# Earlier loads of the context's rows, and another place for a copy between the maxima of an attention step

## The diff under test

The waits and the two loads of the context move up from behind the MLP to ScalarE's queue behind the seventh tile's squares, ahead of the modulation's loads. In the second attention VectorE copies the turned even block after the first of the two maxima of a step and not after the second.

```diff
@@ def modulation(c), ScalarE
                 if c == 6:
                     act.wait_ge(mod_rowed, 1)
                     load(mods[0:EARLY_SUMS * P].rearrange("(r c) -> r c", c=P), mod_row[:], rows_stored)
+                    act.wait_ge(merged, 1)
+                    for m in range(CT):
+                        load(xr[m][:], t["ctx"][m * P:(m + 1) * P, :], x_loaded[m])
                 if c == 7:
                     act.wait_ge(rows_stored, 32)
                     first_loads()
@@ def norms_of_block_2(), ScalarE
-                act.wait_ge(merged, 1)
-                for m in range(CT):
-                    load(xr[m][:], t["ctx"][m * P:(m + 1) * P, :], x_loaded[m])
                 for m in range(CT + 1):
@@ the second attention, VectorE
                 if s < len(PAIRS2):
                     maximum_2(2 * s)
-                    maximum_2(2 * s + 1)
                 if s <= len(PAIRS2) and not both_on_act(s - 1):
                     copy_even(s - 1)
+                if s < len(PAIRS2):
+                    maximum_2(2 * s + 1)
```

## The computation

```python
h_x = _modulate(x, g_pre_mix[l], sh1, sc1)
h_c = _modulate(ctx, g_pre_mix[l], csh1, csc1)      # rmsnorm(ctx, gain) * (1 + scale) + shift
u_x, q_x, k_x, v_x = _project(h_x, w_in[l])
u_c, q_c, k_c, v_c = _project(h_c, w_in[l])
...
s_loc = jnp.where(col_mask, s_loc + bias, -jnp.inf)
s_ctx = jnp.einsum('bnqhd,bkhd->bhnqk', q_r, k_ctx) * scale
s = jnp.concatenate([s_loc.reshape(...), s_ctx], axis=-1)
p = jax.nn.softmax(s, axis=-1)
o = einsum(p_loc, v_b) + einsum(p_ctx, v_ctx)
```

## The kernel as it stood

| | |
|---|---|
| median of 3 runs | 1147.7 us (1146.7 to 1148.54) |
| the profiled execution | 1146.67 us, span 1144.8 us |
| granted TensorE clock, mean | 0.998 |
| TensorE / VectorE / ScalarE / GpSimd busy | 98% / 69% / 46% / 6% |
| chain of waits | TensorE 88%, VectorE 6%, ScalarE 2%, issue 2%, DMA 1% |

### One profiled run, no edit

One profiled execution on the slowest core, in us unless ns is written; L12 is line 12 of the kernel. 1 busy time (PEld: TensorE's weight loads), 2 busy tenths in 40 slices (PEclk: granted clock), 3 DMA queues, 4 the chain that ended last, 5 costly groups with the idle time before them and its releaser, 6 DMA issues.

```text
span 1144.8 us, 15884 instructions
## 1 busy us (share of the span) xinstructions
PE 1125.3 (98%) x5971; PEld 915.9 (80%) x5973; DVE 795.1 (69%) x1155; ACT 530.7 (46%) x888; POOL 68.8 (6%) x59
## 2 busy tenths in 40 slices
PE   7999999999999999999999999999999999999997
PEld 6877776698888888888798886678988888888886
DVE  6887567778777677586788775848565746647735
ACT  7745434545544544453541113845554545445431
POOL 0000000000001001000000003400000000000000
PEclk9999999999999999999999999999999999999999
DMA  9422211238675576655427862035354654554401
GB/s 315 135 65 74 74 38 57 75 113 238 180 214 159 150 217 156 191 171 168 162 68 240 287 208 48 21 127 184 73 156 122 157 157 112 153 140 121 137 1 74
DMA packets 94083, 158.46 MB, mean 138 GB/s; under 512 B 10440, under 2 KB 43192, under 8 KB 94008
## 3 DMA queue, kind: packets, MB, share of 16 engines
q1 hardware_dynamic: 78338, 123.77, 33.2%
q0 software_dynamic: 9792, 18.88, 9.8%
q10 hardware_dynamic: 5878, 14.81, 3.9%
HBM read 154.52 MB, written 2.14 MB: 137 GB/s over the span
## 4 chain that ended last, share of the span: by engine, by line
PE 88%; DVE 6%; ACT 2%; issue 2%; DMA 1%; ACTq 0%; DVEq 0%
PE gemm L1501 17%; PE gemm L1503 17%; PE gemm L1502 17%; PE gemm L1858 5%; PE gemm L1859 5%; PE gemm L1860 5%; PE aux L1858 2%; PE aux L1859 2%; PE aux L1860 2%; PE gemm L1559 2%; PE aux L1749 1%; PE gemm L1789 1%; PE aux L2008 1%; PE gemm L1791 1%; PE gemm L1790 1%
## 5 line engine op out<-in xcount | busy, mean ns | idle before, releaser
L1501 PE MATMUL gemm<-xt_hi,w_hi 128*128 128x512 f32 (+1 forms) x704 | 254.3, 361 | 0.3 <-DVE xt_lo L2120 0.3
L1502 PE MATMUL gemm<-xt_lo,w_hi 128*128 128x512 f32 (+1 forms) x704 | 253.5, 360 | 0.0
L1503 PE MATMUL gemm<-xt_hi,w_lo 128*128 128x512 f32 (+1 forms) x704 | 253.5, 360 | 0.0
L1501 PEld LDWEIGHTS gemm<-xt_hi,w_hi 128*128 128x128 f32 x704 | 132.7, 188 | 20.7 <-DVE xt_lo L2120 0.5
L1503 PEld LDWEIGHTS gemm<-xt_hi,w_lo 128*128 128x128 f32 x704 | 132.7, 188 | 20.1
L1502 PEld LDWEIGHTS gemm<-xt_lo,w_hi 128*128 128x128 f32 x704 | 132.7, 188 | 19.8
L1253 ACT ACTIVATE h<-gemm 128x512 f32<-128x512 f32 x64 | 38.2, 597 | 169.4 <-PE gemm L1503 153.7
L2472 DVE TENSOR_TENSOR w_lo<-raw_x,w_hi 128x1024 fp32r<-128x1024 f32 x48 | 57.2, 1222 | 72.8 <-ACT w_hi L1232 72.8
L1858 PE MATMUL gemm<-w_hi,part_hi 128*128 128x512 f32 x240 | 93.4, 389 | 0.0
L1859 PE MATMUL gemm<-w_lo,part_hi 128*128 128x512 f32 x240 | 93.4, 389 | 0.0
L1860 PE MATMUL gemm<-w_hi,part_lo 128*128 128x512 f32 x240 | 93.4, 389 | 0.0
(11 more groups left out here) (311 smaller groups left out, 2175.3 us busy)
## 6 DMA issues: line engine op xcount, KB each, us to landing
w_raw<-in_w_in SPq DMA_DIRECT2D x31, 512.0 KB, 5.4
raw_u<-in_w_up SPq DMA_DIRECT2D x28, 512.0 KB, 5.4
raw_u<-in_w_mlp_in SPq DMA_DIRECT2D x28, 512.0 KB, 5.1
wm_late<-in_w_mod_turned SPq DMA_DIRECT2D x24, 512.0 KB, 4.8
wm<-in_w_mod_turned SPq DMA_DIRECT2D x22, 512.0 KB, 4.5
raw_x<-in_w_down POOLq DMA_DIRECT2D x18, 512.0 KB, 7.4
raw_x<-in_w_mlp_out POOLq DMA_DIRECT2D x18, 512.0 KB, 6.7
w_raw<-in_w_out SPq DMA_DIRECT2D x16, 512.0 KB, 4.7
```

Source lines behind the costliest of these rows:

```text
L1501: pe.matmul(bank, lh, rh, start=(k == 0), stop=False)
L1502: pe.matmul(bank, lh, rl, start=False, stop=False)
L1503: mm = pe.matmul(bank, ll, rh, start=False, stop=(k == KT - 1))
```

## Forecast, written ahead of the run

TensorE is busy in the second attention, but a two-step loop through maxima, second exponential and odd copy ties its order. Loss 4.35 us minus 1.6 us from earlier loads: 2.75 us longer, about 1150.4 us, between 1147.6 and 1152.2.

## Timing with the edit

The edit hardly moved the run time (+0.25%).

| | before | after |
|---|---|---|
| median | 1147.14 us (12 runs, 1146.42 to 1148.54) | 1149.85 us (12 runs, 1149.58 to 1150.2) |
| ratio | | 1.0025, 95% interval 1.0017 to 1.0033 |
| span of the profiled execution | 1144.8 us | 1147.8 us |

The change makes the kernel 2.7 us slower. A ratio with its interval is estimated from all the runs and need not be the quotient of the two medians. The page of the kernel after hardly shows the loss: TensorE is busy for as long as before (1125.3 us there).

What follows compares the result with a forecast made beforehand.

Steps and rivals of the forecast that it cites:

- the earlier first turn: Second attention: VectorE's copy between the maxima frees a step's first turn earlier, which the value products do not wait for.
- The strongest way to the other side: Second attention: earlier first turn reorders the loop, values stop waiting for the odd copy; only 1.6 us gain left, 1146.1 us.
- the two waits of TensorE, 1.37 and 0.38 us: TensorE's idle time at the turns of the context's rows; 1.75 us at most to win, 1.6 us counted.
- nothing later gives it back: After the second attention comes dense TensorE work, which recovers none of the 4.35 us lost.

## Review

### Why the prediction was right

The main cause of the outcome, 2.7 us slower (ratio 1.0025, 1.0017 to 1.0033), is the new place of VectorE's copy together with ScalarE's order. ScalarE's copy of the turned odd block (the odd copy) stands behind the second exponential of a step, and the exponential waits for the second maximum, which the change puts behind a 0.69 us copy on VectorE. TensorE then waits for the odd copy ahead of its value products, seven times, 5.1 us in all; the trace of before lists no such wait. The stretch of the attention from the scores of step 2 to the last value products grew by 4.39 us. The copy's move alone made the kernel 4.5 us slower (1151.77 against 1147.29 us). With the odd copy put ahead of the exponential as well, the seven waits and the loss were gone (ratio 1.0004, 0.9995 to 1.0013), though the second maximum was as late as ever. The earlier loads of the context gave 1.6 us back, by the medians of a kernel with that part alone.

Point by point:

- Step said: the value products are what a step waits for, through maxima, second exponential and odd copy. Right. Before, the odd copy of step 2 ended at 709.05 and the values started at 709.19, so a delay on that path had nowhere to hide. In the trace after, each link is there in turn: VectorE's copy at 705.08, the second maximum ending at 706.96, the exponential after 1.16 us of idling, the odd copy at 707.85, the values at 708.60 after a wait of 0.96 us. The Trainium skill, "PSUM — Partial Sum Buffer", section "Engine vs sequencer instructions", says that the queues of ScalarE and VectorE are strict first in, first out. The trace agrees: the odd copy's block had been turned by 705.99, and it started at 707.85, behind an exponential with which it has nothing to do.
- Step said: 0.72 us in each of steps 2, 6, 10 and 14, and 0.49 us in 4, 8 and 12, where the turn of the denominators covers the rest; 4.35 us in all. Measured: the attention's stretch grew from 56.73 to 61.12 us, by 4.39 us; step by step, TensorE lost 0.72 to 0.74 us in each of the four and 0.48 to 0.50 us in each of the three. With the copy moved in the three latter steps only, the stretch grew by 1.56 us, 0.52 us each, which leaves 0.71 us for each of the four.
- Step said: the earlier first turn that the change allows is worth nothing, since the values do not wait for it. Right in this order: it started 0.13 us nearer to the scores in step 2 and 0.20 us in step 4, and the wait ahead of the values only grew by that. The strongest way to the other side, that the loop settles into an order without the wait, did not come about; it took the other order on ScalarE.
- Step said: the earlier loads of the context win 1.6 us, and the two waits of TensorE, 1.37 and 0.38 us, are the most there is to win. The direction was right, the sum behind the number was not. The first wait went; the second stayed at 0.37 us, because VectorE makes the second row tile behind the first (its last product for it starts 5.61 us behind that for the first before, 5.60 us after). In the one pair of traces TensorE reached the attention 1.32 us earlier. Nor is 1.75 us a limit: in five traced executions with the loads in the old place the first wait was 1.37 to 2.12 us, and the forecast took the shortest of them for the kernel's. The loads' move alone gave 1145.71 against 1147.29 us, 1.58 us less, ratio 0.9987 (0.9978 to 0.9997); that this meets the 1.6 us so closely is in part luck.
- Step said: nothing later gives it back. Right: the stretch ended 3.07 us later (4.39 - 1.32), and the span is 3.0 us longer.
- The time: 2.75 us was forecast and 2.71 us measured. The 1150.4 us is 0.55 us above the 1149.85 measured because it starts from the median of three runs before, 1147.7 us, and twelve runs gave 1147.14.

### What to carry to other kernels

When an operation is moved earlier on one engine, follow what it pushes back through the other engines' queues to the next thing that the limiting engine waits for, and count the whole length at every place where that path has no slack. The price of an order on one engine hangs on the order on another: with the odd copy behind the exponential, VectorE's copy between the maxima cost 4.6 us of the attention (56.73 to 61.31 us); with the odd copy ahead of it, the same move shortened the traced stretch by 1.2 us (57.65 to 56.41 us), one trace each. The times of those two kernels do not tell them apart (ratios to the kernel before 1.0008, 0.9999 to 1.0018, and 1.0004, 0.9995 to 1.0013), and neither is faster than before. Try such orders together, and compare the length of the stretch, since busy shares do not move. And before a wait for a load is put into a sum, read it in more than one execution: here it went from 1.37 to 2.12 us.

### What was not expected of the hardware

TensorE's busy time in the attention was 55.68 us in 56.73 before and 55.71 us in 61.12 after: all of the 4.39 us was idle time of the engine that does nearly all of the work.

The wait that the earlier loads take away could cost more than its length. In two of the five traced executions with the loads in the old place, those with waits of 1.91 and 2.12 us, the granted clock of TensorE then fell to 0.50 of full speed, the lower of its two levels (1.2 GHz), at 554 to 556 us in the one and 552 to 554 us in the other; a product took 0.63 us there instead of 0.39, and the second turn came 6.63 and 6.65 us behind the first instead of 5.56. In a third execution with a wait of 2.09 us the clock stayed at 1.00, so the wait did not bring the fall every time. With the loads moved it stayed at 1.00 from 544 to 564 us in both traces. How often the fall comes, and whether it is why the times before are spread over 2.1 us (1146.42 to 1148.54) and those after over 0.6 us (1149.58 to 1150.2), is open.

The loads of the context, issued 7.0 us earlier, did not bring the modulation's loads forward or push them back by much, though all are issued by ScalarE: VectorE's first product with them started at 543.15 us before and at 543.32 after, and at 543.17 to 543.64 in the other traces.
